# Sparse expert layer: where the bias of the first layer enters its banks, and what TensorE waits for before it opens them

## The edit

For experts 1 to 31 the bias matmuls no longer open the banks. The first weight product of each bank opens it, behind a wait for the clipping of that bank alone (the count of `hg` for banks 0 and 1, of `hu` for 2 and 3); the common wait for both `hu` clippings is gone. The bias matmuls, and the wait for the bias's load, move behind the third unit's place: after the transposes of the activation, ahead of unit 2, and they add to open banks. Expert 0 stays as it was.

```diff
--- before.py
+++ after.py
@@ -1634,11 +1634,12 @@
                                         src[:, (4 * half + k) * P:(4 * half + k + 1) * P], ident[:, :])
                 last.then_inc(signal, 1)
 
-            def hidden_bias():
-
+            def hidden_bias(e, start):
+
+                pe.wait_ge(bias_landed, e * 64 + 64)
                 for n in range(4):
                     pe.matmul(banks[n][:, :], onesb[32 * n:32 * n + 3, :], bias_now[32 * n:32 * n + 3, :],
-                              start=True, stop=False)
+                              start=start, stop=False)
 
             def output_bias(j):
 
@@ -1671,8 +1672,8 @@
             def products_h(e, turn0=False):
 
 
-                pe.wait_ge(bias_landed, e * 64 + 64)
-                hidden_bias()
+                if turn0:
+                    hidden_bias(e, True)
                 pe.wait_ge(xl_set, e * 2 + 2)
                 if turn0:
                     first_units(AHEAD)
@@ -1681,6 +1682,7 @@
                         pe.wait_ge(act_set, e)
                         for half in range(2):
                             transpose_half(sg, half, aT_ready)
+                        hidden_bias(e, False)
                     if turn0 and k == 4:
                         slots(2)
                     if turn0 and k == 6:
@@ -1690,8 +1692,10 @@
                         transpose_half(xg, 1, xT_ready)
                     pe.wait_ge(wl_set, number(e, k) + 1)
                     for n in range(4):
+                        if not turn0 and k == 0:
+                            pe.wait_ge(hg_set if n < 2 else hu_set, e * 2 + (n % 2 - 1))
                         last = three_products(banks[n][:, :], xh[:, k, :], xl[:, k, :], slot(k, turn0, SPLIT),
-                                              slice(512 * n, 512 * n + 512), k == KD - 1)
+                                              slice(512 * n, 512 * n + 512), k == KD - 1, k == 0)
                     last.then_inc(unit_used, 1)
 
             def last_products_y():
@@ -1740,7 +1744,6 @@
 
             products_h(0, True)
             with pe.Fori(1, NE - 1) as e:
-                pe.wait_ge(hu_set, e * 2)
                 products_h(e)
                 pe.wait_ge(al_set, e * 2)
                 pe.wait_ge(gathered, e * 16 + 32)
@@ -1748,7 +1751,6 @@
                 products_y(e, KD, range(0, 2))
                 transpose_half(xg, 1, xT_ready)
                 products_y(e, KD, range(2, 4))
-            pe.wait_ge(hu_set, 2 * NE - 2)
             products_h(NE - 1)
             pe.wait_ge(al_set, 2 * NE - 2)
             products_y(NE - 1, KD, range(0, 3))
```

## The program it belongs to

```python
def expert_block(args):
    tok, g, e = args
    xb = x_pad[tok]
    hb = xb @ w_exp1[e] + b_exp1[e]            # 1024 -> 2048, first layer
    hg = jnp.minimum(hb[:, :D_EXPERT], SWIGLU_LIMIT)
    hu = jnp.clip(hb[:, D_EXPERT:], -SWIGLU_LIMIT, SWIGLU_LIMIT)
    act = (hu + 1.0) * (hg * jax.nn.sigmoid(SWIGLU_ALPHA * hg))
    y = act @ w_exp2[e] + b_exp2[e]            # 1024 -> 1024, second layer
    return y * g[:, None].astype(y.dtype)
```

## The kernel as it stood

| what | value |
|---|---|
| median of three runs | 1558.76 us (1557.83 to 1564.27) |
| the profiled execution: its own time | 1560.15 us |
| the profiled execution: span of the trace | 1558.2 us |
| TensorE busy (PE) | 1504.3 us, 97% |
| VectorE busy (DVE) | 1295.5 us, 83% |
| ScalarE busy (ACT) | 999.8 us, 64% |
| HBM read and written | 451.82 MB and 23.51 MB, 305 GB/s over the span |

### Its profile

How to read it: one execution, slowest core, us unless ns; L and a number is a source line. 1 busy time by engine, 2 the same in 40 slices (tenths; PEclk the granted TensorE clock), 3 DMA queues, 4 the chain that set the end, 5 groups by cost and what they waited for, 6 DMA issues and landing times.

```text
span 1558.2 us, 20021 instructions
## 1 busy us (share of the span) xinstructions
PE 1504.3 (97%) x6831; PEld 1199.5 (77%) x6832; DVE 1295.5 (83%) x1189; ACT 999.8 (64%) x886; POOL 247.5 (16%) x138
## 2 busy tenths in 40 slices
PE   7899988999789999999999999999999999999997
PEld 4478875488668888888888888888888888888886
DVE  2578045654789999999999999999999999999995
ACT  3524244422567777777777677777777777777774
POOL 0024441320350101110000011110001101010001
PEclk9999999999599999999999999999999999999999
DMA  7112221122899999999999999999999999999993
GB/s 269 55 54 88 88 108 54 52 87 84 283 330 370 383 376 368 367 371 367 374 376 380 388 378 376 370 368 366 373 366 382 380 382 378 366 370 364 380 362 133
DMA packets 99685, 458.44 MB, mean 294 GB/s; under 512 B 15692, under 2 KB 18400, under 8 KB 66794
## 3 DMA queue, kind: packets, MB, share of 16 engines
q1 hardware_dynamic: 89034, 439.13, 72.6%
q0 software_dynamic: 10624, 18.95, 5.1%
HBM read 451.82 MB, written 23.51 MB: 305 GB/s over the span
## 4 chain that ended last, share of the span: by engine, by line
PE 68%; DMA 3%; DVE 1%; issue 1%; ACT 0%; POOL 0%; POOLq 0%; ACTq 0%
PE bank L1652 22%; PE bank L1654 21%; PE bank L1653 21%; PE bank L1633 4%; DMA out_y<-hg 2%; DVE wl L1484 1%; PE bank L1640 1%; DMA out_y<-y,slot_tab 1%; DMA xg<-in_w_exp,slot_tab 0%; DVE rows_sb_r L1484 0%; DMA xg<-xn_rows,row_in 0%; ACT wh L1386 0%; POOL out_y L1258 0%; DVE hg L1498 0%; DVE xl L1490 0%
## 5 line engine op out<-in xcount | busy, mean ns | idle before, releaser
L1484 DVE TENSOR_TENSOR wl<-ring,wh 128x2048 fp32r<-128x2048 f32 x256 | 577.8, 2287 | 39.4 <-ACT wh L1386 39.1
L1386 ACT ACTIVATE wh<-ring 128x2048 fp32r<-128x2048 f32 x254 | 479.2, 1915 | 44.1 <-DMA ring<-in_w_exp 34.7
L1652 PE MATMUL bank<-wh,xh 128*128 128x512 f32 x760 | 300.6, 396 | 0.0
L1654 PE MATMUL bank<-wh,xl 128*128 128x512 f32 x760 | 297.2, 391 | 0.0
L1653 PE MATMUL bank<-wl,xh 128*128 128x512 f32 x760 | 296.5, 390 | 0.0
L1484 DVE TENSOR_TENSOR rows_sb_r<-ring,x_sb_r 128x2048 fp32r<-128x2048 f32 x128 | 287.3, 2285 | 0.1
L1386 ACT ACTIVATE x_sb_r<-ring 128x2048 fp32r<-128x2048 f32 x128 | 240.6, 1910 | 12.7 <-DMA ring<-in_w_exp 12.4
L1247 POOL DMA_INDIRECT xg<-xn_rows,slot_tab x29 | 56.9, 1962 | 745.1 <-PE bank L1633 745.1
L1652 PEld LDWEIGHTS bank<-wh,xh 128*128 128x128 f32 x760 | 143.1, 188 | 36.2 <-issue 7.2
L1654 PEld LDWEIGHTS bank<-wh,xl 128*128 128x128 f32 x760 | 143.1, 188 | 30.5
L1653 PEld LDWEIGHTS bank<-wl,xh 128*128 128x128 f32 x760 | 143.2, 188 | 29.1
(11 more groups left out here) (297 smaller groups left out, 2310.8 us busy)
## 6 DMA issues: line engine op xcount, KB each, us to landing
ring<-in_w_exp SPq DMA_DIRECT2D x384, 1024.0 KB, 8.9
ring<-in_w_in SPq DMA_DIRECT2D x6, 2048.0 KB, 8.3
x_sb<-in_x SPq DMA_DIRECT2D x8, 512.0 KB, 4.2
ring<-in_w_out SPq DMA_DIRECT2D x2, 2048.0 KB, 8.2
ring<-in_w_proj_a SPq DMA_DIRECT2D x1, 2048.0 KB, 7.4
ring<-in_w_proj_b SPq DMA_DIRECT2D x1, 2048.0 KB, 7.5
xn_rows<-rows_sb SPq DMA_DIRECT2D x4, 512.0 KB, 4.6
out_y<-x_sb SPq DMA_DIRECT2D x4, 512.0 KB, 13.0
```

What stands on the lines that cost most here:

```text
L1386: act.activation(high(w), ring[:, q, :], ACT.Copy).then_inc(wh_set, 1)
L1484: dve.tensor_tensor(low(w), ring[:, q, :], high(w).bitcast(F32), ALU.subtract).then_inc(wl_set, 1)
L1652: pe.matmul(bank, a_high, high(w)[:, cols], start=start, stop=False)
L1654: return pe.matmul(bank, a_low, high(w)[:, cols], start=False, stop=stop)
```

## On the chip

Run time stayed within half a per cent, down by 0.18%.

| | before | after |
|---|---|---|
| median of twenty runs (lowest to highest) | 1559.26 us (1556.45 to 1564.27) | 1555.76 us (1553.41 to 1560.10) |
| ratio to before | 1 | 0.9982, 95% interval 0.9974 to 0.9989 |
| the profiled execution: its own time | 1560.15 us | 1560.10 us |
| its span | 1558.2 us | 1558.4 us |
| TensorE busy | 1504.3 us | 1507.5 us |

The profiled execution of after is the slowest of its kind: what lies ahead of the expert loop took longer in it, and VectorE began the low half of expert 1's tokens (`xl`) at 447.01 instead of 443.81 us. So the two traces are compared from that moment: 1558.2 - 443.81 = 1114.4 us before, 1558.4 - 447.01 = 1111.4 us after, 3.0 less.

The account below looks back on a forecast made before the run. TensorE was taken to set the expert loop's time; 1558.8 + 1.2 (31 turns) - 1.9 (expert 1's opening) = 1558.1 us, no change. Predicted 1558.0 us, between 1552.0 and 1563.0; chances 0.15 faster, 0.75 same, 0.10 slower.

Parts of the forecast that it names:

- the gain that it put: Whole kernel: +1.2 us over the turns and -1.9 us once before expert 1, taking 1558.8 to 1558.1 us.
- TensorE bounds the loop: Expert loop, 700 to 1500 us: TensorE is busy all 800 us, VectorE 770, so only TensorE's own sequence counts.
- The opening of expert 1's banks brings 1.9 us and stays: Before the second expert: clipping holds TensorE until 447.63, bank 0 is free at about 445.7; 1.9 us gained once, kept.
- The boundary gives back 0.33 us a turn: Boundary between turns: moving the bias products away frees 0.33 us, from 1011.15 to 1011.48.
- The bias costs 0.38 to 0.43 us in the middle: Behind the transposes: the bias costs the freed 0.33 us again, plus perhaps 0.05 to 0.1 for one more switch.
- The 0.19 that I had left at the boundary: Boundary between turns: it costs 0.52 us with its bias, of which the change was to take away only 0.33.
- Waits between the banks, each for its own clipping, cost nothing: Loop's head: the added waits are long fulfilled and priced at zero, as twelve products run between two waits without a gap.
- The turn gets 0.04 us longer: Each of 31 turns: boundary saving against bias and switch behind the transposes, put at +0.04 us, +1.2 us in all.
- as much behind the transposes as was freed and 0.05 to 0.1 on top: Each turn's middle: the 0.33 us freed at the boundary returns, plus perhaps 0.05 to 0.1 for a short/full product switch.
- the 0.04 and 1.2 that it put: Expert loop: the estimated lengthening, +0.04 us a turn and +1.2 us over 31 turns.

## Looking back

### Why the prediction was right, and where its steps missed

**What set the outcome.** The change gained 2.8 us of 1559 (0.9982, interval 0.9974 to 0.9989), and most of that is made once, ahead of expert 1: TensorE opens its first bank 1.94 us after VectorE begins the low half of the tokens (`xl`), where it took 3.82. With the common wait for all four clippings put back alone, the start came 4.04 us after that moment, the first transposes 1.99 us later than with the change, and the time rose from 1555.76 to 1557.91 us. In the 30 turns that follow the clippings are long done, and moving the bias there is nearly a wash. The forecast, no change at 1558.0 us between 1552.0 and 1563.0, held; the gain that it put was 0.7 us.

**TensorE bounds the loop: right.** It is busy for all of 700 to 1500 us before and after. Without the bias products of experts 1 to 31 an undisturbed turn fell from 35.05 to 34.51 us. The margin is small, though: in the profiled execution of that kernel, the slowest of four, about half of the turns then waited for VectorE, and the mean of 30 turns was 34.78.

**The opening of expert 1's banks brings 1.9 us and stays: right.** It brought 1.88 in the two traces, and it was still there at the first transposes behind it: 9.14 us after VectorE begins `xl` instead of 11.83, part of which is the moved bias.

**The boundary gives back 0.33 us a turn: too small.** It gave back 0.52: from the last product of a turn to the second of the next it was 0.98 us and is 0.46, the pace of products in mid-turn. The 0.19 that I had left at the boundary was not the loop's own cost but that of the switch into the short bias products and out of them.

**The bias costs 0.38 to 0.43 us in the middle: too small as well.** From the transposes to the second product behind them 1.10 us became 1.63, so 0.53. The two errors cancel, because the same price stands on both sides of the sum; that the total came out near is not owed to knowing the price. The step that failed is this price: I counted the 0.33 from the first bias product to the next full one as its cost, but the gap ahead of it and the slow first product behind it belong to it. With the bias products apart, one ahead of each bank, a single one cost 0.52 us, as much as four side by side, and the kernel took 1607.8 us. So the price here is the switch, and the three others ride along. The Trainium skill's page "TensorEngine Tiling (Array Packing)", section "Key Properties", says that a change of the tiling mode drains TensorE and that different tiles load and multiply in parallel; the 0.52 for one and for four agree with that, though the trace doesn't name the mode that the bias products use.

**Waits between the banks, each for its own clipping, cost nothing: right.** The products of the first unit follow at 0.23 us, and so do those across the loop's jump.

**The turn gets 0.04 us longer: wrong sign.** The forecast's own terms, as much behind the transposes as was freed and 0.05 to 0.1 on top, add up to 0.05 to 0.1 a turn, 1.6 to 3.1 us in all, and not to the 0.04 and 1.2 that it put. The turn got 0.04 shorter, 35.05 against 35.07 and 35.11 in turn. From the last product of a turn to the transposes it was 1017.08 - 1010.83 = 6.25 us and is 1016.94 - 1011.27 = 5.67, so 0.58 went there in all, as the products behind the bias had run a little slower too, and 0.53 came back. With the bias ahead of the second weight unit instead, between full products, the turns stayed at 35.08 and 35.10, so this little comes from the place behind the transposes.

**What the prediction didn't see: a wait that the bias had covered.** At the loop's head the bias needed no tokens, so it ran while VectorE ended their low half; now a full product stands there that needs it. In the trace of after, with the `xl` row of VectorE and the products of TensorE:

```profile
1430.90 1.28 DVE L1490 TENSOR_TENSOR xl<-bank,xh 128x512 fp32r<-128x512 f32 x2
...
1432.08 0.39 PE L1655 MATMUL bank<-wh,al 128*128 128x512 f32 x1
...
1432.45 0.49 PE L1653 MATMUL bank<-wh,xh 128*128 128x512 f32 x1
```

`xl` ends at 1432.18, and the product starts 0.27 later, 0.37 us behind its predecessor instead of 0.23. In the trace before, the least distance from that end to the first weight product was 0.88 us, in these rows:

```profile
1219.86 1.28 DVE L1490 TENSOR_TENSOR xl<-bank,xh 128x512 fp32r<-128x512 f32 x2
...
1222.02 0.50 PE L1652 MATMUL bank<-wh,xh 128*128 128x512 f32 x1
```

The three turns of after in which `xl` ended this late grew to 35.20, 35.33 and 35.25 us, so that its 30 turns brought 1052.70 - 1052.18 = 0.5 us and not the 1.2 of 30 x 0.04.

**And a small gain at the two ends.** The first of the 31 moved biases now lies behind expert 1's first transposes, which come 9.14 us after VectorE begins `xl` instead of 11.83; that is 2.69 less, 1.88 of it the opening and 0.81 the bias and a little granted clock. The last of them falls into a wait that was there anyway, ahead of the last expert's transposes, which start at 1535.01 in both traces. The trace before and then after:

```profile
1535.01 1.09 PE L1633 MATMUL bank<-ident,sg 128*128 128x128 f32 x8 [1.15 <-DVE sg L1514]
```

```profile
1535.01 1.09 PE L1633 MATMUL bank<-ident,sg 128*128 128x128 f32 x8 [0.61 <-DVE sg L1514]
```

The wait for VectorE shrank from 1.15 to 0.61 us, the 0.54 of the bias. In sum 2.69 at the start and 0.52 in the turns, less 0.2 behind the last transposes, make the 3.0 us by which the two traces differ.

**What stays open.** About 2 us of the gain are shown by the wait put back: 1.99 at the first transposes in the traces. The times go the same way, 2.15 us between the medians and 1.6 by the ratios, but the intervals of the two ratios overlap (0.9974 to 0.9989 with the change, 0.9983 to 1.0001 with the wait back), so the size rests on one trace each. The rest, around 1 us, is read from the traces of before and after alone, as the second interval includes 1. What an earlier opening brings also hangs on the granted clock behind it. With the bias ahead of the second weight unit TensorE opened as early, 1.94 us after VectorE began the low half of the tokens, but ran at half clock for longer, and the first transposes came 10.85 us after that moment instead of 9.14; the kernel took 1557.51 us. Why the clock stayed low for longer there was not tested. When VectorE begins that low half also differs between the traces, from 442.50 us to 447.01; it waited there for a transfer in some and for ScalarE in others.

### What to carry to other kernels

Price a short matmul between full ones by the distance between the full products around it, not by its own rows: here the switch in and out was the cost, 0.52 us for one as for four, it moved with the matmuls, and pulling the four apart cost 1.58 us a turn. A finer wait pays only where the coarse one is the last to end, so count how often the trace shows it binding before multiplying by the number of turns. Before moving work away from a loop's head, see which wait it covered there.

### What the runs showed of the hardware

- One bias product of three contracted rows between full products cost 0.52 us, and four side by side on different rows also 0.52 to 0.53, by the distance between the full products around them.
- TensorE's loop jump and fulfilled waits cost nothing between full products: 0.23 us from start to start across them, as elsewhere. The 0.35 us without a weight load at the old loop's head, which the profile calls issue, belonged to the bias that came next: the same 0.35 stood ahead of the bias when it was moved between full products inside the turn. The weight loads of the bias before the change, and then of the bias moved there:

```profile
1011.15 0.10 PEld L1640 LDWEIGHTS bank<-bias_now,onesb 3*128 3x128 bf16 x4 [0.35 <-issue]
```

```profile
1013.85 0.10 PEld L1641 LDWEIGHTS bank<-bias_now,onesb 3*128 3x128 bf16 x4 [0.35 <-issue]
```

- Around the wait ahead of expert 1 the granted clock fell to half, 1.2 of 2.4 GHz, and products ran at 0.43 us instead of 0.23. TensorE had been idle since about 442 us before the change, until 447.63, and since about 446 after it, until 448.95. By the stretches of the trace the clock was 0.50 from 446 to 452 us before, and 0.50 in 450 to 452 us after. Two stretches of before and then two of after, with the busy us of PE, PEld, DVE, ACT and POOL, the granted clock, DMA share and GB/s:

```profile
444.00:446.00 2.00, 0.00 (x0) 0.00 (x0) 2.00 (x4) 1.98 (x2) 1.39 (x3) 0.84 1.03 423
446.00:448.00 2.00, 0.37 (x4) 0.12 (x4) 1.97 (x4) 1.99 (x3) 1.57 (x2) 0.50 1.03 423
```

```profile
448.00:450.00 2.00, 1.05 (x3) 0.90 (x4) 2.00 (x4) 1.98 (x2) 1.39 (x3) 0.84 1.04 431
450.00:452.00 2.00, 2.00 (x6) 1.54 (x5) 1.93 (x4) 1.99 (x3) 1.70 (x2) 0.50 1.01 407
```
